# The opening of a fused projection stage: three weight strips per tile of x instead of two, and a different order of small loads and splits

**Profiler page.** The page is one execution under the profiler, slowest core; times in us unless marked ns, Lnnn a source line. Parts: engine busy times, 40 slices in busy tenths (PEclk is TensorE's granted clock), DMA queues, the critical chain, the costliest instruction groups (busy, mean ns, idle before and its releaser), DMA issues. The chain is left out here.

```text
span 976.1 us, 14862 instructions; the slowest of 8 cores (971.1 to 976.1 us)
## 1 busy us (share of the span) xinstructions
PE 879.7 (90%) x5583; PEld 802.8 (82%) x5583; DVE 658.1 (67%) x1036; ACT 534.3 (55%) x895; POOL 206.8 (21%) x230
## 2 busy tenths in 40 slices
PE   4999999976989889899799999999976899899995
PEld 3888888975978779798799999999975799777774
DVE  5653533456898979887656555565467679688885
ACT  6442621344788787777545434433347556367674
POOL 4500000036484765743250000000000011100000
PEclk9999999985999999999899999999997899999998
DMA  8122331330000000000635578654402466379993
GB/s 256 34 66 75 99 116 44 115 98 1 1 8 2 1 9 2 1 2 1 196 128 164 160 217 248 185 157 161 114 1 87 125 207 195 100 216 314 314 311 119
DMA packets 44143, 113.46 MB, mean 116 GB/s; under 512 B 5652, under 2 KB 6200, under 8 KB 44064
## 3 DMA queue, kind: packets, MB, share of 16 engines
q1 hardware_dynamic: 42992, 110.74, 37.1%
q0 software_dynamic: 1072, 1.69, 0.8%
HBM read 111.89 MB, written 0.52 MB: 115 GB/s over the span
## 5 line engine op out<-in xcount | busy, mean ns | idle before, releaser
L147 PE MATMUL PS<-XH,WHI 128*128 128x512 f32 (+3 forms) x392 | 124.2, 357 | 25.0 <-DVE WLO L334 16.1
L147 PE MATMUL PS<-XL,WHI 128*128 128x512 f32 (+3 forms) x392 | 121.1, 349 | 0.0
L147 PE MATMUL PS<-XH,WLO 128*128 128x512 f32 (+3 forms) x392 | 120.9, 348 | 0.0
L329 ACT CAST WHI<-W 128x1024 fp32r<-128x1024 f32 (+1 forms) x45 | 46.5, 1036 | 119.1 <-PE PS L147 103.2
L147 PEld LDWEIGHTS PS<-XH,WHI 128*128 128x128 f32 (+1 forms) x392 | 74.4, 195 | 34.3 <-issue 12.7
L3068 PE MATMUL PS<-XH,XL 128*128 128x296 f32 x440 | 98.7, 299 | 0.0
L2415 ACT CAST rppr<-PS 128x384 fp32r<-128x384 f32 (+2 forms) x160 | 74.7, 485 | 36.5 <-PE PS L2771 34.4
L2638 DVE TENSOR_TENSOR rppr<-PS,rppr 128x384 fp32r<-128x384 f32 (+2 forms) x160 | 84.5, 558 | 13.8 <-ACT rppr L2415 13.0
L2626 DVE TENSOR_REDUCE rnmr<-PS 128x1 f32<-128x640 f32 (+3 forms) x80 | 76.7, 958 | 12.8 <-PE PS L2760 11.9
L147 PEld LDWEIGHTS PS<-XL,WHI 128*128 128x128 f32 (+1 forms) x392 | 75.1, 195 | 7.3
L147 PEld LDWEIGHTS PS<-XH,WLO 128*128 128x128 f32 (+1 forms) x392 | 74.8, 194 | 7.1
(11 more groups left out here) (417 smaller groups left out, 2336.5 us busy)
## 6 DMA issues: line engine op xcount, KB each, us to landing
lstridedr<-tail_w SPq DMA_DIRECT2D x69, 512.0 KB, 11.8
W<-nsa_in SPq DMA_DIRECT2D x20, 512.0 KB, 4.1
W<-w SPq DMA_DIRECT2D x20, 512.0 KB, 4.3
W<-sb_in SPq DMA_DIRECT2D x16, 512.0 KB, 5.0
mland2r<-w SPq DMA_DIRECT2D x10, 512.0 KB, 4.1
mland3r<-w SPq DMA_DIRECT2D x10, 512.0 KB, 4.1
mland4r<-w SPq DMA_DIRECT2D x10, 512.0 KB, 4.2
mland5r<-w SPq DMA_DIRECT2D x10, 512.0 KB, 4.4
```

Source lines behind the costliest of these rows:

```text
L147: last = nc.tensor.matmul(out[:, span.psum(part)], w[:, k, :], x[:, k, part], start=(k == 0 and w is whi and x is xh), stop=(k == n - 1 an ...
L329: self.nc.scalar.copy(self.m.WHI[:, slot, 0:n, 0:cols], self.m.W32[:, slot, 0:n, 0:cols]).then_inc(self.high, 1)
```

**Old kernel.**

- time, median of three runs: 976.72 us (976.60 to 977.17)
- profiled execution: 977.67 us, span 976.1 us
- TensorE busy over the span: 879.7 us (90%)
- VectorE, ScalarE, GpSimd busy: 658.1, 534.3, 206.8 us
- TensorE busy in 60-80, 80-100, 100-120 us: 20.00, 19.53, 19.01 of 20 us
- TensorE busy in 120-140 us, and in each 20 us from there to 200 us: 19.94, then 20.00
- TensorE busy in 200-220, 220-240 us (next stage begins): 14.27, 11.42 of 20 us
- core spans: 971.1 to 976.1 us

**Reference program.**

```python
def _rmsnorm(x, g):
    xf = x.astype(jnp.float32)
    y = xf * lax.rsqrt(jnp.mean(xf * xf, axis=-1, keepdims=True) + RMS_EPS)
    return (y * g.astype(jnp.float32)).astype(x.dtype)

def _nsa_mixer(h, w_in, gate_b, cmp_pe, cmp_w1, cmp_w2, w_out, slopes):   # h = _rmsnorm(x, g), (1, 1024, 1024)
    proj = h @ w_in                                                       # w_in: 1024 x 2608
    q, kc, vc, ksl, vsl, kw, vw, gt = jnp.split(proj, cuts, axis=-1)
    gates = jax.nn.sigmoid(gt + gate_b)
    kc = _compress(kc, cmp_pe[0], cmp_w1[0], cmp_w2[0])                   # gelu(flat @ w1) @ w2
    ...                                                                   # three attention branches, gated sum
    return o @ w_out

for i in range(2):                       # NSA layer, then a stick-breaking layer
    h = h + mixer_i(_rmsnorm(h, mix_norm_g[i]))
    h = h + _swiglu(_rmsnorm(h, ffn_norm_g[i]), w1[i], w3[i], w2[i])
return _rmsnorm(h, final_norm_g)
```

**Change tried.** The first stage opens with three strips per tile of x. Tile 0 of x comes in two halves of 512 tokens; of each of the three strips the first two k-tiles are loaded (128 KB) and split ahead of the remaining six (384 KB); the gains and the first such piece are issued by ScalarE's queue. Strips 2 and 3 have places of their own for their split parts, strip 3's output has PSUM slot 3, and its weights are loaded and split during the opening. The squares are added on VectorE instead of GpSimd, each a tile or more behind the split of x; the matmuls with ones stand behind strip 0's last tile; a table of ScalarE is asked for ahead of the root. Some clearing moves from job 3 to job 6. The core of the diff:

```diff
+    x_half, w_first = sems(nc, f"i{tag}", "xhalf", "xother"), sems(nc, f"i{tag}", "wfirst0", "wfirst1", "wfirst2")
+    early_high, early_low = sems(nc, f"i{tag}", "earlyhigh", "earlylow")
+    third_in, = sems(nc, f"i{tag}", "thirdin")
+    EARLY, OPENING = 2, 3
+
+    def open_tile(name, i, dt=F32R):
+        return m.at(f"f{name}{tag}", big + i * t, [P, KT, P], dt)[:]
+
+    pieces_in = [m.W32[:, 0], m.W32[:, 1], open_tile("third", 3, F32), m.W32[:, 1]]
+    pieces_hi = [m.WHI[:, 0], m.WHI[:, 1], open_tile("thirdhi", 1), open_tile("fourthhi", 11)]
+    pieces_lo = [m.WLO[:, 0], m.WLO[:, 1], open_tile("thirdlo", 2), open_tile("fourthlo", 15)]
...
-        return strip_psum(m, OUTPUTS.index(n) % PSUM_SLOTS)
+        o = OUTPUTS.index(n)
+        return strip_psum(m, o if o < 4 else (o - 4) % PSUM_SLOTS)
...
-            sp.dma_start(m.gains[:], gains).then_inc(gains_in, 16)
-            for k in range(KT):
+            sp.dma_start(m.H[:, 0, 0:HALF], x[:, 0, 0:HALF]).then_inc(x_half[0], 16)
+            sp.dma_start(m.H[:, 0, HALF:], x[:, 0, HALF:]).then_inc(x_half[1], 16)
+            for n in range(1, OPENING):
+                sp.dma_start(pieces_in[n][:, 0:EARLY], strip_of(nsa_in, JOBS[n][1])[:, 0:EARLY]).then_inc(w_first[n], 16)
+            for k in range(1, KT):
                 sp.dma_start(m.H[:, k, :], x[:, k, :]).then_inc(x_in[k], 16)
-                if k < 2:
-                    load(k)
+                if k == 1:
+                    for n in range(OPENING):
+                        sp.dma_start(pieces_in[n][:, EARLY:], strip_of(nsa_in, JOBS[n][1])[:, EARLY:]).then_inc(
+                            (st.loaded[0], st.loaded[1], third_in)[n], 16)
             sp.dma_start(m.place[:], place).then_inc(bias_in, 16)
             sp.dma_start(m.gate_bias[:], gate_b.partition_broadcast(P)).then_inc(bias_in, 16)
-            for n in range(2, N):
+            sp.wait_ge(st.low, 4)
+            sp.dma_start(pieces_in[3], source(JOBS[3])).then_inc(st.loaded[1], 16)
+            for n in range(4, N):
...
-            for k in range(1, KT):
-
-                pool.wait_ge(squared, k + 1)
-                before = sq[:, 0, :] if k == 1 else acc[:]
-                nc.gpsimd.tensor_tensor(acc[:], before, sq[:, k % 4, :], ALU.add).then_inc(accumulated, 1)
-                pool.wait_ge(accumulated, k)
...
-                    st.split_high(act, n, n % 2, n // 2 + 1, cols=width(JOBS[n]))
+                    st.split_high(act, n, n % 2, n // 2 + n % 2, cols=width(JOBS[n]))
+
+            def early_strip(n):
...
+                nc.scalar.copy(pieces_hi[n][:, 0:EARLY], pieces_in[n][:, 0:EARLY]).then_inc(early_high, 1)
+
+            def first_tile():
+                act.wait_ge(gains_in, 16)
+                for half, cols in enumerate(EVERY.parts):
+                    act.wait_ge(x_half[half], 16)
+                    nc.scalar.activation(m.XH[:, 0, cols], m.H[:, 0, cols], ACT.Copy,
+                                         scale=m.gains[:, 0, 0:1]).then_inc(x_high, 1)
+                    if half == 0:
+                        early_strip(0)
...
+            def rest_of_strip(n):
+                act.wait_ge((st.loaded[0], st.loaded[1], third_in)[n], 16)
+                nc.scalar.copy(pieces_hi[n][:, EARLY:], pieces_in[n][:, EARLY:]).then_inc(st.high, 1)
+
+            def fourth_strip():
+                act.wait_ge(st.loaded[1], 32)
+                nc.scalar.copy(pieces_hi[3], pieces_in[3]).then_inc(st.high, 1)
...
+            def logarithm_table():
+                act.wait_ge(made, 2)
+                nc.scalar.activation(rstd[:, 0:1], m.eps[:, 0:1], ACT.Ln)
...
+            nc.scalar.dma_start(m.gains[:], gains).then_inc(gains_in, 16)
+            nc.scalar.dma_start(pieces_in[0][:, 0:EARLY], strip_of(nsa_in, JOBS[0][1])[:, 0:EARLY]).then_inc(w_first[0], 16)
+            first_tile()
+            early_strip(1)
+            early_strip(2)
+            x_tile(1)
+            for n in range(OPENING):
+                rest_of_strip(n)
+            x_tile(2)
+            square(0)
+            for k in range(3, KT):
                 x_tile(k)
-                if k < 2:
-                    split(k)
+                square(k - 2)
+            square(KT - 2)
+            square(KT - 1)
+            fourth_strip()
             act.wait_ge(accumulated, KT - 1)
             nc.scalar.copy(acc_hi[:], acc[:]).then_inc(acc_high, 1)
-            split(2)
+            logarithm_table()
...
+            def x_tile(k, cols=EVERY.all, half=0):
+                dve.wait_ge(x_high, k + (1 if k or half else 0) + 1)
+                nc.vector.scalar_tensor_tensor(out=m.XL[:, k, cols], in0=m.H[:, k, cols], scalar=m.gains[:, 0, k:k + 1],
+                                               in1=m.XH[:, k, cols].bitcast(F32), op0=ALU.mult,
                                                op1=ALU.subtract).then_inc(x_low, 1)
...
+            def accumulate(k):
+                dve.wait_ge(squared, k + 1)
+                if k >= 2:
+                    dve.wait_ge(accumulated, k - 1)
+                before = sq[:, 0, :] if k == 1 else acc[:]
+                nc.vector.tensor_tensor(acc[:], before, sq[:, k % 4, :], ALU.add).then_inc(accumulated, 1)
...
-            extras = {3: [clear, lambda: x2_low_parts(0, 0)], 4: [lambda: x2_low_parts(0, 1)],
...
+            extras = {3: [lambda: x2_low_parts(0, 0)], 4: [lambda: x2_low_parts(0, 1)],
+                      6: [add_bias, clear], 8: [only_real], 11: [lambda: x2_low_parts(1, 0)],
...
+            x_tile(0, EVERY.parts[0])
+            early_strip(0)
+            x_tile(0, EVERY.parts[1], 1)
+            early_strip(1)
+            early_strip(2)
+            x_tile(1)
+            for n in range(OPENING):
+                rest_of_strip(n)
+            x_tile(2)
+            x_tile(3)
+            for k in range(4, KT):
                 x_tile(k)
-                if k < 2:
-                    split(k)
+                accumulate(k - 3)
+            accumulate(KT - 3)
+            accumulate(KT - 2)
+            accumulate(KT - 1)
+            rest_of_strip(3, 0)
...
-                if opens and o >= PSUM_SLOTS:
-                    pe.wait_ge(st.drained, 2 + o - PSUM_SLOTS + 1)
-                slot, out = n % 2, out_psum(job_output(n))
+                if opens and o == 3:
+                    pe.wait_ge(rooted, 1)
+                elif opens and o >= 4:
+                    pe.wait_ge(st.drained, 2 + (o - 4 if o < 7 else o - PSUM_SLOTS) + 1)
+                out = out_psum(job_output(n))
+                whi, wlo = (pieces_hi[3], pieces_lo[3]) if n == 3 else (m.WHI[:, n % 2], m.WLO[:, n % 2])
...
+            for n in range(OPENING):
+                pe.wait_ge(early_low, n + 1)
+                for half, cols in enumerate(EVERY.parts):
+                    if not n:
+                        pe.wait_ge(x_low, half + 1)
+                    for w, xs in ((pieces_hi[n], m.XH), (pieces_hi[n], m.XL), (pieces_lo[n], m.XH)):
+                        nc.tensor.matmul(out_psum(n)[:, cols], w[:, 0, :], xs[:, 0, cols],
+                                         start=(w is pieces_hi[n] and xs is m.XH), stop=False)
+            for k in range(1, KT):
+                pe.wait_ge(x_low, k + 2)
+                for n in range(OPENING):
+                    if k == EARLY:
                         pe.wait_ge(st.low, n + 3)
-                    last = strip_tile_products(nc, out_psum(n), m.WHI[:, n], m.WLO[:, n], m.XH, m.XL, k, KT, EVERY)
+                    last = strip_tile_products(nc, out_psum(n), pieces_hi[n], pieces_lo[n], m.XH, m.XL, k, KT, EVERY)
                     if k == KT - 1:
                         last.then_inc(st.multiplied, 1)
-
-            pe.wait_ge(rounded, 1)
-            pe.wait_ge(acc_low, 1)
-            pe.wait_ge(made, 4)
-            for part in (acc_hi, acc_lo):
-                for cols in EVERY.parts:
-                    last = nc.tensor.matmul(strip_psum(m, 3)[:, cols], m.ones[:], part[:, cols], start=(part is acc_hi),
-                                            stop=(part is acc_lo))
-            last.then_inc(summed, 1)
+                        if not n:
+                            sum_squares()
             for n in range(2, N):
-                multiply(n)
+                if n > 2:
+                    multiply(n)
```

More of the change, by code:

```diff
@@ L1915, in split, with square @@
                 if n < N:
-                    st.split_high(act, n, n % 2, n // 2 + 1, cols=width(JOBS[n]))
+                    st.split_high(act, n, n % 2, n // 2 + n % 2, cols=width(JOBS[n]))
+            def early_strip(n):
+                act.wait_ge(w_first[n], 16)
+                nc.scalar.copy(pieces_hi[n][:, 0:EARLY], pieces_in[n][:, 0:EARLY]).then_inc(early_high, 1)
[13 more added lines that the diff above has]
+                nc.scalar.copy(pieces_hi[3], pieces_in[3]).then_inc(st.high, 1)
             def x_tile(k):
                 act.wait_ge(x_in[k], 16)
-                if k == 0:
```

(70 more changed lines are left out.)

**Outcome.** New time over old: 0.9979, so close to no change.

The changed kernel takes 974.66 us (median; 976.70 us before, same chip), ratio 0.9979 with an interval of 0.9969 to 0.9989. In a second session, on one chip with its own runs of before, the ratio was 0.998 (0.9969 to 0.9991). It is faster by 0.2%, where 0.77% was forecast, and outside the forecast range.

A forecast was written before the change was run, and what follows sets the result against it. TensorE was taken to bound the stage. The opening's gain of 8.1 us, less 0.6 us for short waits, took 976.70 us to 969.2 us, 80% between 966.5 and 972.5 us; faster by over 0.2%: 0.92.

The forecast's parts named there:

- TensorE bounds the stage, and an earlier opening reaches the end: Stage of the change: TensorE almost never idle from 17 to 200 us, so stage and program behind gain what first strips gain.
- 7.8 us for the first matmul: Opening: with half a tile of x and 128 KB of weights, the first matmul starts at 7.8 us, before at 11.64 us.
- Loads don't stop it: Opening: at 325 GB/s the 3.1 MB that tile 2 needs are there near 15 us, with TensorE still at tile 1.
- The pace of 0.43 us per matmul: Opening: TensorE's first 14 matmuls again take 6 us, 0.43 us each, then 0.229 us each.
- the way to the other side: Opening: three strips' weights delay x, TensorE stands in short gaps and stays slow; kernel 995 us; chance of slower 0.04.
- the slow pace for all 148 matmuls: Opening, part of the way to the other side: 0.43 us for each matmul, ending at 72 us; kernel 995 us.
- VectorE gets its time back without GpSimd: Opening: VectorE's 3.0 us per tile returns to 1.28 us; with a square's add it stays under 18 matmuls' 4.1 us.
- I take off 0.6 us for short waits: Opening and later drains: short waits cost 0.6 us of the gain.
- The gain in the span is the gain in the time: Whole kernel, not stated in the forecast: its 969.2 us had no term for time outside the spans.
- 8.1 us forecast for the opening: Opening: strip 2 done at 44.5 us, where before it ended near 52.6 us; 8.1 us less.

**Why the prediction was half right.**

- **TensorE bounds the stage, and an earlier opening reaches the end: right.** The fourth strip of weights begins at 46.6 us in place of 52.0 us (mean of all cores, in four traced executions of the changed kernel, with and without added untaken code and one load moved, and in three of the kernel before). The same traces have a lead of 5.0 us where the last matmuls of the projection begin (200.6 in place of 205.6 us), and the longest span falls from 974.2 to 970.4 us.
- **"7.8 us for the first matmul": right.** It started at 7.3 to 8.3 us on the eight cores.
- **"Loads don't stop it": wrong, about 2 us.** The forecast had all that the third tile of x needs there near 15 us. The tile landed at 18.3 us, behind the remaining 384 KB of each of three strips, and TensorE, which had done its 36 matmuls of the first two tiles by 18.7 us, stood until 20.89 us (1.5 to 2.3 us on the eight cores). Two things were missed. The DMA engines were full (a share of 0.98 to 1.04) at 311 to 320 GB/s, as before, and shared by later tiles. And GpSimd, freed of the adds, now issues its tables of 288, 64 and 36 KB at 2 to 3.4 us, in the middle of the opening, where it issued them at 37.4 to 38.7 us. By an estimate from these rows the 388 KB take 1.2 us at 315 GB/s, so they can be a part of the wait and not all. The strips' pieces were late as well: ScalarE waited 1.70 and 0.60 us for two of them and had split the last at 17.95 us, so the tile alone, had it come earlier, would have brought 0.4 us. The pace of 0.43 us per matmul ended after 10 matmuls, not 14, which gave back some 0.8 us. So of the way to the other side that the forecast named, half came true: three strips' weights delay x. The other half, the slow pace for all 148 matmuls (whose 995 us should add up to 996), did not. No run took this wait away; it is read from the traces, and how much of it each cause makes is not shown.
- **VectorE gets its time back without GpSimd: right.** A split fell from 2.99 us (17.96 us for six) to 1.28 us. The 1.7 us were lost in GpSimd's company only: in the kernel before, on core 1, the six stood beside GpSimd's adds (six of them busy for 20.15 us from 16.93 us), and the first tile's split, made at 8.47 us, before GpSimd's first add at 13.41 us, took 1.28 us too.
- **"I take off 0.6 us for short waits": too small.** The opening gave 5.5 us and the longest span 3.8 us, so 1.7 us went on the way: 0.5 us by the end of the projection, the rest in the stages behind it, for which the forecast had no loss. Part stands near 62, 95 and 127 us as waits of 0.2 to 2.7 us for low splits of weights, worst on core 1, where 2.68 us of idleness went with a granted clock of 0.50 up to 70 us. ScalarE's wait of 5.3 us for two small loads explains that one: the later of them, 128 KB, is not read by the copy that waits. But it is not what the end lost: with the load that it does read issued ahead and waited for alone, on one chip, the longest span was 970.8 us as without. Nor is it chance in the slowest core, since the mean of the cores' spans fell by 4.0 us only. What took the 1.7 us stays open.
- **The gain in the span is the gain in the time: wrong, and the main cause of the small result: 2.3 us of the 6.0 us that were missed, the largest single part.** The forecast (7.5 us less than before, where 1.5 us came) had no term outside the spans. The change lengthened VectorE's program by 17 instructions; behind the last instruction of the kernel an 8 KB packet of instructions then comes on q14 (at 2.1 us on core 1, 2.1 to 3.0 us on the eight cores), the last update of a semaphore stands at 2.8 us on core 1 instead of 1.8 us, and the device time stands 4.0 us above the longest span instead of 1.7 us. This is shown both ways with no change to what runs: 17 instructions added to the kernel before in a branch that is not taken made it slower, 977.7 against 975.6 us (distance 3.6 us against 1.7); 111 added to the changed kernel brought the distance from 4.1 to 1.8 us on one chip, and the time from 974.4 to 972.6 us. The late packet is there on every core of every traced kernel of that length, and on none of the others.

The sum: 8.1 us forecast for the opening, less 2.6 us (2.1 us, mostly the wait for the third tile, and an end of the third strip before at 52.0 us in the mean of the cores, where the forecast took 52.6 us from core 1), less 1.7 us between, less 2.3 us outside, is 1.5 us.

The traces end each core's span with one instruction, the branch over the fallback on TensorE's sequencer: it takes 4.5 us on core 1 of the changed kernel (4.1 to 4.8 us in all traces), with the late packet and without it. The 2 us stand behind it: with the late packet the last update is at 2.7 to 4.5 us, without it at 1.7 to 1.8 us. Why an 8 KB packet comes so late at this length, and what waits for it, is not shown.

**What to carry to other kernels.**

When spans fall and the time doesn't, subtract the longest span from the device time, before and after: a few instructions more can add a piece of instruction loading behind the kernel's end, worth 2 us here, and padding with instructions that are never taken tells it from real work. Three lengths of VectorE's program were run (228,288, 229,376 and 236,480 bytes) and only the second paid; where exactly the cost sets in is not shown. When an engine is freed, look at what stood behind its work in program order: its loads now start earlier, among those that the opening needs. A wait that is seen on the slowest core of one traced execution is a suspect, not a cause; here its removal changed nothing in the longest span (970.8 us with and without).

**What the runs showed of the hardware that was not expected.**

- The length of a program matters when nothing else does: 1,088 bytes more of VectorE code that is never run took the kernel before from 975.6 to 977.7 us, 1.9 us of it outside the spans.
- Opening a second hardware queue cost nothing outside the spans: on the kernel before the distance was 1.8 us with it and 1.7 us without.
- In one wait of 2.68 us, which ended at 64.3 us, TensorE's granted clock fell to 0.50: 0.95 in the mean from 60 to 64 us, 0.50 from 64 to 68 us and 0.70 from 68 to 72 us. The wait of 2.15 us that ended at 20.89 us was followed by a granted clock of 1.00.

```profile
60.00:64.00 4.00, 1.61 (x10) 0.87 (x8) 3.96 (x4) 3.95 (x4) 0.00 (x0) 0.95 0.00 0
64.00:68.00 4.00, 3.71 (x9) 2.97 (x10) 3.96 (x5) 0.00 (x0) 0.00 (x0) 0.50 0.43 131
68.00:72.00 4.00, 4.00 (x14) 3.19 (x13) 2.01 (x3) 0.00 (x0) 0.00 (x0) 0.70 0.27 44
```

These rows are busy time by stretch on core 1 of the changed kernel: 9 and 14 matmuls in 4 us, where 17 fit at the full clock (0.229 us each), so by an estimate from them the lower clock cost about as much again as the wait lasted.
